# Rows of the first two expert blocks picked on TensorE, routing products placed between its steps, last two experts added in memory

**Profile.** How to read it: one execution, slowest core, us unless ns; L and a number is a source line. 1 busy time by engine, 2 the same in 40 slices (tenths; PEclk the granted TensorE clock), 3 DMA queues, 4 the chain that set the end, 5 groups by cost and what they waited for, 6 DMA issues and landing times.

```text
span 1334.5 us, 28532 instructions
## 1 busy us (share of the span) xinstructions
PE 1140.2 (85%) x10978; PEld 526.0 (39%) x10979; DVE 489.4 (37%) x1224; ACT 200.0 (15%) x297; POOL 225.2 (17%) x392
## 2 busy tenths in 40 slices
PE   7999999976979997979998979879798989798740
PEld 3445554543434442433443424333333434343220
DVE  2283462443323332433433323333332333233217
ACT  2114321011111111111111111111111111111101
POOL 2000022001112221212221212121221212121113
PEclk9999999986989998999999999998998999998885
DMA  9303005349699999999999999999999999999987
GB/s 346 117 1 126 16 1 225 153 174 413 253 414 425 391 425 427 425 427 425 426 425 426 426 427 426 420 424 425 425 426 425 420 428 415 424 426 425 427 352 300
DMA packets 51088, 463.78 MB, mean 348 GB/s; under 512 B 9052, under 2 KB 10264, under 8 KB 25976
## 3 DMA queue, kind: packets, MB, share of 16 engines
q1 hardware_dynamic: 41184, 441.89, 79.4%
q0 software_dynamic: 7632, 20.85, 4.0%
q10 hardware_dynamic: 2248, 0.71, 0.2%
HBM read 446.65 MB, written 16.78 MB: 347 GB/s over the span
## 4 chain that ended last, share of the span: by engine, by line
DMA 56%; PE 29%; SPq 5%; DVE 5%; issue 3%; ACT 0%; POOL 0%; ACTq 0%; POOLq 0%; DVEq 0%
DMA W<-in_w_up_dram 54%; PE B L1151 11%; PE B L1376 8%; PE B L1272 4%; PE B L1391 3%; SPq L306 2%; SPq L311 1%; SPq L386 1%; DMA W<-yrow 1%; SPq L388 1%; DMA yrow<-misc,idx_s 1%; DMA misc<-hsrow,idx_g 1%; DVE W L1123 1%; PE B L1295 0%; PE B L1167 0%
## 5 line engine op out<-in xcount | busy, mean ns | idle before, releaser
L1376 PE MATMUL B<-W,misc 128*32 128x512 f32 x4992 | 590.4, 620 | 117.6 <-DMA W<-in_w_up_dram 82.0
L1376 PEld LDWEIGHTS B<-W,misc 128*32 128x32 f32 x4992 | 184.3, 112 | 473.9 <-issue 464.3
L1391 PE MATMUL B<-W,misc 128*32 128x256 f32 x4992 | 289.7, 383 | 2.5 <-DMA W<-in_w_down_dram 1.6
L1391 PEld LDWEIGHTS B<-W,misc 128*32 128x32 f32 x4992 | 189.6, 112 | 126.9 <-issue 56.0
L1047 DVE TENSOR_TENSOR misc<-B,misc 128x512 f32<-128x512 f32 x78 | 53.9, 691 | 418.5 <-PE B L1376 418.5
L1151 PE MATMUL B<-W 128*128 128x512 f32 x384 | 169.5, 597 | 0.0
L672 ACT ACTIVATE misc<-misc 128x256 f32<-128x256 f32 x78 | 32.5, 416 | 839.8 <-DVE misc L1049 839.8
L503 POOL COPY idx_g<-idx_tab 128x1 uint32 (+1 forms) x79 | 15.0, 190 | 596.5 <-DVE misc L1078 577.7
L1151 PEld LDWEIGHTS B<-W 128*128 128x128 f32 x384 | 72.0, 192 | 84.6 <-issue 84.6
L515 POOL DMA_INDIRECT yrow<-misc,idx_s x78 | 78.4, 1006 | 148.4 <-DVE misc L1066 148.4
L672 ACT ACT_TABLE_LOAD x78 | 100.1, 1283 | 4.8 <-DVE idx_tab L1024 3.5
(11 more groups left out here) (267 smaller groups left out, 487.0 us busy)
## 6 DMA issues: line engine op xcount, KB each, us to landing
W<-in_w_up_dram SPq DMA_DIRECT2D x128, 2048.0 KB, 11.6
W<-in_w_down_dram SPq DMA_DIRECT2D x64, 2048.0 KB, 9.8
W<-in_w_in_dram SPq DMA_DIRECT2D x6, 2048.0 KB, 18.9
W<-yrow SPq DMA_DIRECT2D x4, 2048.0 KB, 14.7
W<-in_x_dram SPq DMA_DIRECT2D x8, 512.0 KB, 5.0
W<-in_w_out_dram SPq DMA_DIRECT2D x1, 4096.0 KB, 12.8
hres<-W SPq DMA_DIRECT2D x4, 512.0 KB, 3.1
hsrow<-W SPq DMA_DIRECT2D x4, 512.0 KB, 4.0
```

What stands on the lines that cost most here:

```text
L1376: ins = mm(B[0][BT * j:BT * (j + 1), :].rearrange("p (g h c) -> p g h c", g=2, h=2), xT[:, BT * k:BT * (k + 1)], up(par)[:, k, :, :, P * j ...
L1391: ins = mm(B[5][BT * j:BT * (j + 1), 0:QC], aT[:, BT * q:BT * (q + 1)], down(par)[:, q, QC * j:QC * (j + 1)], start=(q == 0), stop=(q == N ...
```

**Starting point.**

| what | value |
|---|---|
| median of the runs | 1337.59 us |
| the profiled execution | 1336.38 us, span 1334.5 us |
| TensorE busy (matmul) | 1140.2 us, 85% of the span |
| VectorE busy | 489.4 us, 37% |
| DMA, whole span | 463.78 MB, mean 348 GB/s |
| DMA, 375 to 403 us | 425 GB/s |
| DMA, 1252 to 1270 us | 425 GB/s |
| chain that ended last | 56% DMA (54% of it up weights), 29% TensorE |

**Reference program.**

```python
def reference(x, ...):                       # (1, 512, 1024)
    xn = rms_norm(h, norm1_gain)
    h = h + hybrid_mixer(xn, w_in, ..., w_out)
    hn = rms_norm(h, norm2_gain)
    h = h + moe_ffn(hn, w_router, b_router, w_up, b_up, w_down, b_down)
    return rms_norm(h, final_gain)

def moe_ffn(x, ...):                         # blocks of tokens of one expert
    top_logit, top_idx = lax.top_k(x @ w_router + b_router, 4)
    gate = softmax(top_logit)
    ...
    hb = xb @ w_up[e] + b_up[e]              # xb: the block's rows of x
    act = h_glu * sigmoid(1.702 * h_glu) * (h_lin + 1.0)   # clamped halves of hb
    yb = (act @ w_down[e] + b_down[e]) * g[:, None]
    return segment_sum(yb, tok_buf)          # a token's four rows are summed
```

**Modification.** Three things are done, and some orders change with them. The rows of the first two blocks (the first and, by its second 32 or the next expert's first 32, the second) are picked out of `xres` by TensorE with one-hot matrices times the norm's factor (`pick_rows`), and not gathered. The products of the routing are issued between the steps of the first block's up product (`between`), and the tables after it (`tables`, `gates_done`). The blocks of the last two experts are added by DMA into `hres` (`scatter_add`) and not written to `yrow`, which is cleared once before; `yrow` is read back ahead of them. The norm's gain is multiplied before its factor is known, and the factor by ScalarE, which also issues the stores of the rows.

```diff
-            sp.wait_ge(s_wt, NT)
-            sp.dma_start(n2row, norm2_gain.broadcast_to([P, D])).then_inc(s_n2row, 16)
+            sp.dma_start(yrow[0:T * TOPK * H, :].rearrange("(p r) (a n) -> p (r a) n", p=P, n=128),
+                         yzero.unsqueeze(1).broadcast_to([P, T * TOPK * H * 2 // P, 128])).then_inc(s_yclear, 16)
...
-            sp.wait_ge(s_hg, NT)
+            sp.wait_ge(s_hgr, NT)
+            for n in range(2):
+                sp.dma_start(n2row[n], norm2_gain[:, 512 * n:512 * (n + 1)].broadcast_to([P, 512])).then_inc(s_n2row, 16)
             first(1, 1)
-            for c in range(NT):
-                if c == NT - 2:
-                    sp.wait_ge(s_hTe, 2 * NT)
-                    first(0, 5)
-                if c == NT - 1:
-                    sp.wait_ge(s_out, 2 * NT)
-                    first(0, 2)
-                    sp.wait_ge(s_bz, 1)
-                    for par in range(2):
-                        load_bias_up(sp, par, slice(par, par + 1))
-                        load_bias_dn(sp, par, slice(par, par + 1))
-                sp.wait_ge(s_hs, c + 1)
-                rows = slice(P * H * c, P * H * (c + 1))
-                sp.dma_start(hres[rows, :].rearrange("(p j) n -> p (j n)", j=H), xres[:, c, :]).then_inc(s_rowst[c], 16)
-                sp.dma_start(hsrow[rows, :].rearrange("(p j) n -> p (j n)", j=H), HS[:, c % 2, :])\
-                    .then_inc(s_rowst[c], 16)
+            first(1, 4)
+            sp.wait_ge(s_hTe, 2 * NT)
+            first(0, 5)
+            sp.wait_ge(s_out, 2 * NT)
+            first(0, 2)
             first(0, 3)
+            sp.wait_ge(s_bz, 1)
+            for par in range(2):
+                load_bias_up(sp, par, slice(par, par + 1))
+                load_bias_dn(sp, par, slice(par, par + 1))
             sp.wait_ge(s_lge, NT)
             first(1, 5)
-            for c in range(NT):
-                sp.wait_ge(s_rowst[c], 32)
+            for c in range(2):
+                sp.wait_ge(s_rowst[c], 16 * (NT // 2))
+            first(1, 0)
+            sp.wait_ge(s_hst, 16 * NT)
+            sp.wait_ge(s_picked, 2)
             first(0, 4)
-            first(1, 0)
-            first(1, 4)
             sp.wait_ge(s_gtab, 1)
-            sp.wait_ge(s_trash, 32)
+            sp.wait_ge(s_trash, 16)
             first(1, 2)
             first(1, 3)
...
-            done = sp.value_load(base_tab[0:1, NE - 1:NE], min_val=1, max_val=NBMAX - 1)
+            done = sp.value_load(base_tab[0:1, NE - 1:NE], min_val=NE - 1, max_val=NBMAX - 2)
+            plain = sp.value_load(base_tab[0:1, NE - 2:NE - 1], min_val=NE - 2, max_val=NBMAX - 3)
+            sp.wait_ge(m_u[3], done)
+            sp.nop(nofuse=True)
+            sp.wait_ge(m_sc, 16 * plain)
+            sp.nop(nofuse=True)
+            for c in range(NT):
+                rows = slice(P * H * TOPK * c, P * H * TOPK * (c + 1))
+                sp.dma_start(yfin[:, c, :], yrow[rows, :].rearrange("(p r) n -> p (r n)", r=H * TOPK))\
+                    .then_inc(f_rows[c], 16)
             sp.wait_ge(m_y, done)
             sp.nop(nofuse=True)
-            sp.dma_start(grow, final_gain.rearrange("(a n) -> a n", a=1).broadcast_to([P, D]))\
-                .then_inc(s_late, 16)
+            sp.dma_start(grow, final_gain.rearrange("(a n) -> a n", a=1).broadcast_to([P, D])).then_inc(s_late, 16)
+            sp.wait_ge(f_ready, 1)
             for c in range(NT):
                 rows = slice(P * H * c, P * H * (c + 1))
                 sp.dma_start(hfin[:, c, :], hres[rows, :].rearrange("(p j) n -> p (j n)", j=H)).then_inc(s_tile[c], 16)
-            sp.wait_ge(f_ready, 1)
-            for c in range(NT):
-                rows = slice(P * H * TOPK * c, P * H * TOPK * (c + 1))
-                sp.dma_start(yfin[:, c, :], yrow[rows, :].rearrange("(p r) n -> p (r n)", r=H * TOPK))\
-                    .then_inc(s_tile[c], 16)
...
             def gather(g):
                 pool.tensor_copy(idx_g[:], idx_tab[:, bass.ts(g, 1)]).then_inc(m_ig, 1)
-                pool.wait_ge(m_ig, g + 1)
+                pool.wait_ge(m_ig, g - 1)
...
-            gather(0)
-            pool.wait_ge(m_xT, 1)
-            gather(1)
+            def scatter_add(g):
+                pool.tensor_copy(idx_s[:], idx_tab[:, bass.ts(g, 1)]).then_inc(m_is, 1)
+                pool.wait_ge(m_is, g + 1)
+                pool.wait_ge(m_ys, g + 1)
+                pool.nop(nofuse=True)
+                pool.indirect_dma_start(out=hres, out_offset=bass.IndirectOffsetOnAxis(ap=idx_s[:, 0:1], axis=0),
+                                        in_=ysb, in_offset=None, compute_op=ALU.add).then_inc(m_sc, 16)
             pool.wait_ge(m_xT, 2)
             gather(2)
             pool.wait_ge(m_xT, 3)
             gather(3)
             pool.wait_ge(s_ytab, 1)
+            pool.wait_ge(s_yclear, 16)
             scatter(0)
-            with pool.Fori(4, total + 1) as g:
+            with pool.Fori(4, add_from + 3) as g:
                 pool.wait_ge(m_xT, g)
                 pool.nop(nofuse=True)
                 gather(g)
...
                 pool.wait_ge(m_sc, 16 * g)
                 pool.nop(nofuse=True)
-                scatter(g)
+                scatter_add(g)
             pool.wait_ge(m_sc, 16 * total)
             pool.nop(nofuse=True)
-            pool.wait_ge(m_xg, 16 * total + 16)
+            pool.wait_ge(m_xg, 16 * g)
             pool.nop(nofuse=True)
...
+                act.activation(HS[:, c % 2, :], HS[:, c % 2, :], ACT.Copy, scale=st[:, 40 + c:41 + c]).then_inc(s_hs, 1)
+                act.wait_ge(s_hs, c + 1)
+                rows = slice(P * H * c, P * H * (c + 1))
+                act.dma_start(hsrow[rows, :].rearrange("(p j) n -> p (j n)", j=H), HS[:, c % 2, :])\
+                    .then_inc(s_rowst[c % 2], 16)
+                act.dma_start(hres[rows, :].rearrange("(p j) n -> p (j n)", j=H), xres[:, c, :]).then_inc(s_hst, 16)
             for c in range(NT):
...
-            def by_row(row, m, r):
-                return row.rearrange("p (m j i r) -> p m r j i", m=4, j=H, r=2)[:, m, r]
-            def by_group(row, m, r):
-                return row.rearrange("p (j m r i) -> p m r j i", j=H, m=4, r=2)[:, m, r]
-            def second_norm(c):
-                dve.wait_ge(s_hr, c + 1)
-                if c >= 2:
-                    dve.wait_ge(s_rowst[c - 2], 32)
-                if c == 0:
-                    dve.wait_ge(s_n2row, 16)
-                for m in range(4):
-                    for r in range(2):
-                        ins = V.scalar_tensor_tensor(by_group(HS[:, c % 2, :], m, r), by_row(xres[:, c, :], m, r),
-                                                     st[:, 40 + c:41 + c], by_row(n2row, m, r), ALU.mult, ALU.mult)
-                ins.then_inc(s_hs, 1)
+            def by_row(row, m):
+                return row.rearrange("p (m j i r) -> p m r j i", m=2, j=H, r=2)[:, m]
+            def by_group(row, m):
+                return row.rearrange("p (j m r i) -> p m r j i", j=H, m=4, r=2)[:, m]
+            def second_gain(c, n):
+                if n == 0:
+                    if c >= 2:
+                        dve.wait_ge(s_rowst[c % 2], 16)
+                    if c == 0:
+                        dve.wait_ge(s_n2row, 32)
+                dve.wait_ge(s_h, 2 * c + n + 1)
+                for m in (2 * n, 2 * n + 1):
+                    ins = V.tensor_tensor(by_group(HS[:, c % 2, :], m), by_row(xres[:, c, 512 * n:512 * (n + 1)], m - 2 * n),
+                                          by_row(n2row[n], m - 2 * n), ALU.mult)
+                ins.then_inc(s_hpre, 1)
...
+                second_gain(c, 0)
                 residual(c, 1)
                 if c == NT - 1:
                     norm_evac(c)
-                second_norm(c)
+                second_gain(c, 1)
...
-            link(V.tensor_scalar(cnt_i[0:NE, 1:2], B[0][0:NE, 0:1], float(BT - 1), None, ALU.add))
+            ranks = B[2][:, 0:NT * NE].rearrange("p (c e) -> p c e", c=NT)
+            lanes = iota_f[:, 1:BT + 1].unsqueeze(1).broadcast_to([P, NT, BT])
+            roots = st[:, 40:44].unsqueeze(2).broadcast_to([P, NT, BT])
+            def picks(n, place):
+                link(V.tensor_tensor(pick[n], lanes, place.unsqueeze(2).broadcast_to([P, NT, BT]), ALU.is_equal))
+                V.tensor_tensor(pick[n], pick[n], roots, ALU.mult).then_inc(s_pick, 1)
+            link(V.scalar_tensor_tensor(rk[:, 0:4], ranks[:, :, 0], 1.0, Mk[:, :, 0], ALU.add, ALU.mult))
+            picks(0, rk[:, 0:4])
...
+            link(V.tensor_tensor(xg, B[3][:, 0:QC], gain_q, ALU.mult))
+            V.transpose(xT, xg).then_inc(m_xT, 1)
             dve.wait_ge(s_rank, 1)
+            V.tensor_scalar(heavier[0:NE, 0:NE], B[5][0:NE, 0:NE], late[0:NE, 0:1], None, ALU.is_lt).then_inc(s_ranked, 1)
+            link(V.tensor_tensor(OHD, OH, ranks.unsqueeze(2).broadcast_to([P, NT, TOPK, NE]), ALU.mult))
+            dve.wait_ge(s_rank, 2)
...
```

(230 more changed lines are left out.)

25 lines of the change are left out of this document (6 added, 19 removed).

**Predicted.** The prediction took the DMA weight stream, about 425 GB/s from 351 us, as the bound. An 8 us earlier front and 6 us shorter tail, together 14 to 15 of 1337.6 us, gave 1323 us, range 1312 to 1333.

**Outcome.** The kernel needs nearly the same time, 0.47% less.

The changed kernel takes 1331.59 us (median of six runs, 1329.28 to 1333.38), beside 1337.47 us for the kernel before in the same runs: a ratio of 0.9953, 95% interval 0.9939 to 0.9967. It is faster by 5.9 us, where 14 to 15 us were forecast.

The account below looks back on a forecast made before the run.

Parts of the forecast that it names:

- the start of the stream of weights: From 351 us to the last weight piece, DMA moves weights at about 425 GB/s; the end falls if this starts earlier.
- the front's gain: Before the weight stream: first up product goes under the routing, so the second starts near 322 us, 8 us earlier.
- the expert counts would stand at about 294 us as before: Start of the front: counts at about 294 us, picks ready near 300, first up product ended near 311.
- the first product under the routing, the tables after it and the gates behind its activation: Front: first up product ends near 311 us; tables and gates take about 11 us more; second product near 322.
- the tail shrinks by 6 us: After the last weights: reads end near 1309 us, sums near 1313, adds and norms about 12 us, last norm near 1324.
- The forecast's way to a slower kernel: Tail: accumulating writes several times slower beside 8 MB read, rows some 25 us later, end near 1345; slower chance 0.08.

**Why the prediction was wrong in size.**

**That the end falls with the start of the stream of weights, and the front's gain reaches the end whole: right in kind, with 2.5 us lost on the way.** With the rows of the second norm's gain loaded early (issued ahead of the first two weight pieces and not behind them), the second up product started 7.0 us earlier than in the changed kernel and the last up weights landed 7.1 us earlier. Beside the kernel before, though, only 0.4 of the 3.0 us by which the second product came earlier reached the last up product in the changed kernel, and 7.5 of 10.0 us with the gain rows early. In the changed kernel the second product itself took 1.0 us longer (9.45 us against 8.45), so the stream started 2.0 us earlier. A further 1.7 us went at an expert of several blocks near 400 us, where 16 matmuls took 3.61 us at a granted clock of 0.53 (close to the lower of its two levels, 1.2 of 2.4 GHz) against 1.92 at 1.00 before, TensorE having waited 2.98 us for weights just ahead of them in both kernels. With the gain rows early the two took 9.32 and 3.52 us. No run shows why the clock was lower there.

**The step that failed: that the expert counts would stand at about 294 us as before, so that the picks are ready near 300 and the second up product starts near 322.** The expert counts are TensorE's count of the tokens of each expert; the picks, the rows of the first block, follow from them. The sum left out that the diff also moves a load. The rows of the second norm's gain had been loaded at 144 us, long before they were needed; the change gives them another place in SBUF and issues them behind the residual input and two 2 MB weight pieces, in one queue. They took from 218.65 to 234.78 us, VectorE stood idle for 10.41 us, TensorE for 4.10 us behind it, and TensorE's products for the next chunk of the output projection started 3.9 us late and took 2.1 us longer, at a granted clock of 0.83 over 20 us against 0.98. The counts came at 298.9 us and not 294.2, and the second product at 327.23. This is the main cause of the small gain: with these two loads put ahead of the two weight pieces, and nothing else altered, VectorE's wait is gone, the counts stand at 292.1 us, the second product starts at 320.20, and the kernel takes 1325.52 us and not 1331.59, 0.9914 of the kernel before and not 0.9953.

The Trainium skill, page "DMA: Bandwidth & Descriptors", section "Queues, rings and completion order", says that each DMA engine takes the descriptors of a ring in the order in which they were put there. The trace agrees: the second of the two weight pieces landed at about 232.3 us and the gain rows right behind it, at 232.5 and 234.7; the same two 256 KB loads have a median of 14.8 us to landing behind the two pieces, and 4.1 us ahead of them.

**That the first product under the routing, the tables after it and the gates behind its activation take 28 us from the counts to the second product: right.** It was 28.4 us in the changed kernel (298.86 to 327.23) and 28.1 with the gain rows early (292.10 to 320.20). Both parts fit as well: the first product ended 17.5 us after the counts, where 17 were forecast, and the rest took 10.9 us, where 11 were.

**That the tail shrinks by 6 us, the reads behind the last weights and only adds and norms left: right in kind, 4.5 us in size.** From the last down product to the end it takes 40.5 us after and 45.0 before. On the scale of the kernel before, the forecast let the sums of each token's rows end near 1313 us and the residual rows arrive by then. On that scale, 0.4 us later than the changed kernel's own, the sums ended at 1314.4 and the residual rows came at 1314.5: these are the missing 1.5 us, for the adds and norms behind them took 11.1 us to the last norm, as forecast (11). What pushed both was the writes with adding: 11.6 and 10.0 us in the chain, where the plain writes before took 6.35 and 2.43. VectorE could not begin its sums before the first of these two had freed the buffer (1298.55 us). With plain writes in their place the rows were released 6.7 us earlier, yet the tail was only 1.0 us shorter, since the 8 MB of reads and their sums end at almost the same time. The forecast's way to a slower kernel, writes with adding several times as long, showed in a weak form: adding cost 4 to 5 us in two of the three writes and 1.9 us in the last, which the 8 MB read beside it lengthened more (8.3 us even without adding, 2.7 in the kernel before), and not enough to matter.

The Trainium skill, page "DMA: Bandwidth & Descriptors", section "Rules for kernel authors", says that an accumulating DMA reads its destination and writes it later. No run here shows that read: the profile counts 446.38 MB read from memory with adding and without. What it shows is that such a write took 10.9 us and the plain one 6.9, both beside the stream of weights, and that the three writes with adding put 288 more packets into their queue (7776 against 7488). What makes the adding slow stays open.

**The sum.** The forecast had 8 us in front and 6 behind. The two spans show 0.4 and 4.5. With the gain rows early they show 7.5 (last down product at 1282.01 and not 1289.53) and 4.7 (a tail of 40.3 us), near the forecast's sizes and 12.2 us together. That the 7.5 comes so near to 8 is in part luck: the counts then stood 2.1 us earlier than before (292.1 against 294.2), which the forecast did not have, and 2.5 us were lost on the way, which it did not have either. The missing part is for the most part the front's, and it hangs on that one load. By the changed front with the old tail, 1336.32 us or 0.9988 (0.9973 to 1.0003) of the kernel before, the measured gain is the tail's within the uncertainty.

**What to carry to other kernels.**

When a diff moves a load, ask at once what stands ahead of it in its queue and who waits for it; half a megabyte behind 4 MB of weights came as late here as the weights did. Take the time at which a forecast's front begins from the changed program and not from the old trace. Where two paths end together, as the writes and the reads do in this tail, mending one of them gains little: 6.7 us on the writes brought 1.0 us at the end.

**What the runs showed of the hardware.**

- An indirect write of 128 rows of 1 KB with adding in memory took 10.9 us beside the stream of weights, the plain one 6.9 us; beside a read of 8 MB it was 11.8 us against 6.9.
- The clear of 8 MB in 512-byte packets reached 284 to 293 GB/s at a DMA share of 0.99 to 1.02 (132 to 144 us), against 425 GB/s of the weight stream at the same share. It ran in a stretch in which the DMA had been idle, and landed 40.3 us after its issue.
- A wait of TensorE for VectorE was followed by slower products: it was idle for 4.1 us ahead of the first chunk's router products (0.94 us before), these took 3.26 us against 1.97, and the 32 products of the output projection behind them 16.05 us against 13.98, at a granted clock of 0.83 against 0.98 from 242 to 262 us.
